# Low-rank expansion products in another order: forward and backward in turn, from opposite halves of the TensorE array

## The chip, the cores and the metric

The kernel runs on one core of one Trainium2 chip. A time is the device time of one execution in microseconds (us); the figure compared is the median over several runs. The engines in this text: TensorE does the matrix products (PE in the profile; PEld is its loading of weights), ScalarE (ACT) and VectorE (DVE) compute elementwise, GpSimd (POOL) gathers and scatters, and SyncE (SP) issues most of the weight transfers. TensorE writes only to PSUM, which has eight banks.

## The reference, cut to what matters

A two-layer backbone works on 384 tokens: 128 context tokens and 256 latent tokens. Each layer multiplies the modulated tokens by an input matrix `w_in`, mixes them in three ways (a two-directional RWKV-7 scan with 6 heads of 64, attention, pooling), projects back, and runs a routed mixture of 16 experts. The part that the change touches is the expansion of the low-rank inputs of the scan. `w_in` gives, among others, `lo_w` and `lo_a`, each with 2 directions x 64 columns. Per direction s:

```python
w_pre = rw_w0 + einsum('blsr,src->blsc', tanh(lo_w), rw_w2)   # r = 64, c = 384
decay = exp(-DECAY_SCALE * sigmoid(w_pre))
a     = sigmoid(rw_a0 + einsum('blsr,src->blsc', lo_a, rw_a2))
```

So each layer has four products (two matrices, two directions) from 64 to 384 columns for all tokens, with a sigmoid behind each.

## The kernel before

Everything is fp32. The 384 tokens are T, a head pair is P = 128 features, and NJ = 3 pairs make the 384 features. A layer is a *front* (products with `w_in`, evacuated by ScalarE), then attention, pooling, the scan, the projection back and the experts. The profile counts two passes, each with its own weight load, for one fp32 product.

The front is written out by hand on each engine in the same order. TensorE takes 41 results one after another into seven PSUM banks in rotation. `front_bank` (L1291) picks bank n % 7 and, from the eighth result on, waits until ScalarE has emptied that bank's former result (`front_cp`). Each finished result raises `front_mm`. ScalarE's `evacuate` (its ACTIVATE is on L1774) waits for `front_mm`, applies a function to the bank, writes SBUF and raises `front_cp`. The eighth bank is left to other work: `rest_rows` (products with a piece of the modulation matrix `w_mod`, L1221) and `rest_turn` (a transpose of their result, L1248), which sit between the front's results.

The order around the change, in both layers: the first three results (L1361; `lo_w`, `lo_a`, `lo_g`), `rest_rows(4)` in layer 0, a feature tile of 8 accumulated products (`feature_tile`, L1308), `lora_out(0)`, `rest_rows(5)`, a feature tile, `rest_turn(5)`, `lora_out(1)`, a transpose of the context keys (L1393), a feature tile, `rest_rows(6)`, and so on to the attention's scores (L903). Six results come from each `lora_out`, results 4 to 9 and 11 to 16 of the front.

The matrices `lora_w2` and `lora_a2` (in the tile `lora_wa`) have the 64 forward rows on partitions 0 to 63 and the 64 backward rows on 64 to 127, and so have `lo_w` and `lo_a`. A product for direction d therefore reads 64 partitions and uses that half of the array's rows, with all 128 columns. Before, `lora_out(d)` makes the six products of one direction (three pairs, two matrices), all in the same half. ScalarE's `lora_out` evacuates in the same order, into `rate` and `b_t`.

VectorE's first use of `rate` is behind result 17 of the front (it waits for 18 evacuations), so behind both calls.

Weights come through a ring of three slots. SP issues their transfers in a fixed order and waits before each for the former user of its slot. Two pieces are halves of 1 MB (L648, L649); the third piece of `w_in` has seven transfers (L660, six of them, and L661). In layer 0 the order is: modulation piece 5 (used by `rest_rows(5)`), third piece of `w_in`, modulation piece 6 (`rest_rows(6)`).

Of the kernel before, what the change touches and what calls it, by code (L numbers as in the profile page):

```python
# [28 lines left out]
T = SEQ + DEC  # L29
NT = T // P  # L30
GRID_W = 64
HD = 64
AH = 6
NJ = AH // 2
# [17 lines left out]
W0, A0, KKP, KAP, RKP, GNG, GNB, PSC, QN, KN, COND, NPAR = 80, 86, 92, 95, 98, 101, 104, 107, 109, 110, 111, 127  # L52
# [68 lines left out]
FRONT = 19 + 12 + 4 + NJ + NJ  # L121
# [89 lines left out]
def build(nc, a, out):  # L211

    y_prompt, y_sample, new_state, new_k, new_v = out
    with ExitStack() as ctx:
# [3 lines left out]
        def sem(name):  # L218
            return ctx.enter_context(nc.semaphore(name))
# [50 lines left out]
        lora_w2, lora_a2 = lora_wa[:, 0:NJ * P], lora_wa[:, NJ * P:2 * NJ * P]  # L270
# [14 lines left out]
        def view(*shape):  # L285
            n = int(np.prod(shape))
            v = region[:, off[0]:off[0] + n]
            off[0] += n
            assert off[0] <= REGION, off[0]
            if len(shape) == 2:  # L290
                v = v.rearrange("p (a b) -> p a b", a=shape[0])
            if len(shape) == 3:
                v = v.rearrange("p (a b c) -> p a b c", a=shape[0], b=shape[1])
            return v
# [5 lines left out]
        b_t = view(2, NJ, T)  # L300
# [32 lines left out]
        lo_w = view(T)  # L333
        lo_a = view(T)
# [12 lines left out]
        rate = view(2, NJ, T)  # L347
# [80 lines left out]
        head_cp, cond_up, front_cp = sem("head_cp"), sem("cond_up"), sem("front_cp")  # L428
# [38 lines left out]
        def tc(t):  # L467
            return slice(t * P, (t + 1) * P)
# [86 lines left out]
        def fresh_pairs(j, which):  # L555

            return psum[:, 2 * j:2 * j + 2, 2 * which * C:2 * (which + 1) * C].rearrange("p e (d n) -> p d e n", d=2)

        def value_bank(j):

            return bank[6 + j % 2]
# [53 lines left out]
        def mod_in_front(l, i):  # L615

            return (0 if l == 0 else MOD_FIRST + TAIL_MODS) <= i < MOD_IN_FRONT[l]
# [265 lines left out]
        def _(pe):  # L883
# [396 lines left out]
            for l in range(DEPTH):  # L1280
# [10 lines left out]
                def front_bank():  # L1291

                    n = FRONT * l + n_front[0]
                    b = n_front[0] % 7
                    if n_front[0] >= 7:
                        pe.wait_ge(front_cp, n - 6)
                    n_front[0] += 1
                    return bank[b]
# [31 lines left out]
                    if mod_in_front(l, i):  # L1330
                        mod_turn(l, i, P)

                def lora_out(d):

                    for j in range(NJ):
                        for w2, lo in ((lora_w2, lo_w), (lora_a2, lo_a)):
                            dst = front_bank()
                            pe.wait_ge(front_cp, FRONT * l + 2)
                            pe.matmul(dst[:, 0:T], w2[d * HD:(d + 1) * HD, tc(j)], lo[d * HD:(d + 1) * HD, :],
                                      start=True, stop=True).then_inc(front_mm, 1)  # L1340

                def rotate(half):
# [42 lines left out]
                rest_turn(4)  # L1385
                pe.wait_ge(small_in, 16 * SMALL * (l + 1))
                lora_out(0)
                rest_rows(5)
                feature_tile(w, 1)
                rest_turn(5)  # L1390
                lora_out(1)
                pe.wait_ge(modt_cp, N_MOD * l + 6)
                pe.transpose(bank[7][:, 0:P], ctx_k[:, :], ident).then_inc(ckt_mm, 1)  # L1393
# [45 lines left out]
                for j in range(NJ):  # L1439
                    dst = front_bank()  # L1440
# [14 lines left out]
                for k in range(4):  # L1455
                    lo = (16, 40)[k // 2]
# [84 lines left out]
                for t in range(NT + 1):  # L1541
                    dst = bank[6][:, NE * t:NE * t + NE]
# [161 lines left out]
        def _(act):  # L1704
            def copy(dst, src):
                return act.activation(dst, src, ACT.Copy)  # L1706
# [28 lines left out]
            def mod_rows(l, i, src=bank[6]):  # L1735
                act.wait_ge(mod_mm, N_MOD * l + i + 1)
                if N_MOD * l + i > 0:
                    act.wait_ge(modt_mm, N_MOD * l + i)
                copy(mod_row[:, :], src[:, 0:P]).then_inc(modr_cp, 1)

            def mod_turned(l, i, lo=0, src=bank[7]):
                act.wait_ge(modt_mm, N_MOD * l + i + 1)
                if l > 0:
                    act.wait_ge(mod_up, l)
                to = 4 * MOD_COLS[i]
                copy(mod_raw[:, to:to + 4, :],
                     src[:, lo:lo + P].rearrange("p (m s) -> p m s", m=4)[:, :, 0:2]).then_inc(modt_cp, 1)
# [17 lines left out]
            def front(l):  # L1765
                def arrived(n):
                    act.wait_ge(front_mm, FRONT * l + n + 1)
                    return bank[n % 7][:, 0:T]

                n = 0  # L1770

                def evacuate(dst, func, **scaled_by):
                    nonlocal n
                    act.activation(dst, arrived(n), func, **scaled_by).then_inc(front_cp, 1)  # L1774
                    n += 1

                def rest_rows(i):

                    if mod_in_front(l, i):
                        mod_rows(l, i, bank[7])  # L1780

                def rest_turned(i):

                    if mod_in_front(l, i):
                        mod_turned(l, i, P)

                def lora_out(d):

                    for j in range(NJ):
                        for dst, col in ((rate, W0), (b_t, A0)):  # L1790
                            evacuate(dst[:, d, j, :], ACT.Sigmoid, bias=par[:, l, col + 3 * d + j:col + 3 * d + j + 1])

                evacuate(lo_w, ACT.Tanh)
                evacuate(lo_a, ACT.Copy)
                evacuate(lo_g, ACT.Sigmoid)
                rest_rows(4)

                evacuate(k_t[:, 0, :], ACT.Copy)
                rest_turned(4)
                lora_out(0)  # L1800
                rest_rows(5)
                evacuate(k_t[:, 1, :], ACT.Copy)
                rest_turned(5)
                lora_out(1)
                act.wait_ge(ckt_mm, l + 1)
                copy(ckt, bank[7][:, 0:P]).then_inc(ckt_cp, 1)
                evacuate(k_t[:, 2, :], ACT.Copy)
                rest_rows(6)

                evacuate(qk[:, 0, :], ACT.Copy)  # L1810
                rest_turned(6)
                for j in range(NJ):
                    evacuate(y_t[:, j, :], ACT.Sqrt)
                rest_rows(7)
                evacuate(qk[:, 1, :], ACT.Copy)
                rest_turned(7)
                evacuate(qk[:, 2, :], ACT.Copy)
                rest_rows(8)
                evacuate(qk[:, 3, :], ACT.Copy)
                rest_turned(8)  # L1820

                evacuate(vp[:, 0, :], ACT.Copy)
                rest_rows(9)
                for m in range(4):
                    evacuate(rs[:, m, :], ACT.Sqrt, bias=eps[:, 0:1], scale=1.0 / HD)
                evacuate(vp[:, 1, :], ACT.Copy)
                rest_turned(9)
                evacuate(vp[:, 2, :], ACT.Copy)
                rest_rows(10)

                evacuate(v_tok[:, 0, :], ACT.Copy)
                rest_turned(10)
                evacuate(v_tok[:, 1, :], ACT.Copy)
                act.wait_ge(khead_mm, l + 1)
                copy(kh_out, bank[7][:, 0:P]).then_inc(kh_cp, 1)
                evacuate(v_tok[:, 2, :], ACT.Copy)

                evacuate(r_t[:, 0, :], ACT.Copy)
                for j in range(NJ):
                    evacuate(v_t[:, j, :], ACT.Copy)  # L1840
                evacuate(r_t[:, 1, :], ACT.Copy)
                rest_rows(11)
                evacuate(r_t[:, 2, :], ACT.Copy)
                rest_turned(11)
# [57 lines left out]
            def rwkv_step(l, s):  # L1902
# [15 lines left out]
                def removals_in(of_step, j):  # L1918

                    act.wait_ge(a_mm, NJ * (l * 3 + of_step) + j + 1)  # L1920
                    act.activation(quads(at_m[:, j]), fresh_pairs(j, 0), ACT.Copy).then_inc(at_cp, 1)
# [199 lines left out]
            for t in range(NT):  # L2121
                act.wait_ge(y_up_s, t + 1)
                dst = y_prompt[0] if t == 0 else y_sample[0, (t - 1) * P:t * P]
# [8 lines left out]
        def _(dve):  # L2132
# [260 lines left out]
            def rwkv_step(l, s):  # L2393
                n = l * 3 + s
                def removals_in(of_step, j):

                    m = NJ * (l * 3 + of_step) + j + 1
                    dve.wait_ge(x_init, m)
                    dve.wait_ge(at_cp, m)
                    dve.copy_predicated(quads(inverse_of(of_step)[:, j]), lev[:, 0, 2:4, :].unsqueeze(2).broadcast_to([P, 2, 2, C]),  # L2400
                                        fresh_pairs(j, 1)).then_inc(at_up, 1)
# [444 lines left out]
```

## Time and profile before

| | |
|---|---|
| time, median of 3 runs | 1097.04 us (1096.77 to 1097.52) |
| profiled execution, first to last instruction | 1098.5 us |
| busy: TensorE, ScalarE, VectorE, GpSimd | 978.4, 331.6, 487.0, 125.4 us |
| granted TensorE clock, mean of the span | 0.960 |
| the 48 passes of the expansion products, L1339 | 16.57 us busy |

The profile is of one execution. Its span is 1.5 us longer than the median of the timed runs. A pass that starts before the former one has ended is counted once in busy time, so a busy time over many passes is shorter than the sum of their durations.

### The profile page before, as it was taken

Reading aid. Unit: us, or ns where it says so; the run is one execution under the profiler, and the core shown is the slowest. Engines: PE = TensorE matmul, PEld = TensorE weight load, DVE = VectorE, ACT = ScalarE, POOL = GpSimd, SP = SyncE. Lnnn points to the kernel's source line nnn. Section 1 sums busy time; section 2 is a strip of 40 time slices with the busy share of each in tenths; the row PEclk is TensorE's granted clock in tenths of the full one; section 3 lists DMA queues with packets and bytes.
Section 4 is the critical chain, followed back from the end, with each engine's and each line's share of the span. In section 5 each row is a group of like instructions: output and inputs, shape, how many; then the busy total and the mean of one; then the engine's idle time right before and its main releaser. Section 6 shows DMA issues by size and latency. Waiting matters only on the chain. (4 is left out here: it accounts for less than half of the span.)

```text
span 1098.5 us, 28631 instructions
## 1 busy us (share of the span) xinstructions
PE 978.4 (89%) x12598; PEld 592.9 (54%) x12598; DVE 487.0 (44%) x1282; ACT 331.6 (30%) x766; POOL 125.4 (11%) x164
## 2 busy tenths in 40 slices
PE   4999998999969999998959999899998899999970
PEld 3866666777844753333247566577776465333320
DVE  0103675355564344332154338654556444433217
ACT  1231116545511222111143311465542032221124
POOL 1300000213000001222100000012300000111110
PEclk9999999999999799999989999999998999999995
DMA  9986655301093377999786664100103673799944
GB/s 349 354 233 215 236 186 207 141 4 50 5 286 135 125 259 282 386 375 370 258 294 193 247 225 167 47 3 4 50 4 108 239 260 121 280 376 387 381 169 163
DMA packets 144600, 224.44 MB, mean 204 GB/s; under 512 B 20732, under 2 KB 98793, under 8 KB 143648
## 3 DMA queue, kind: packets, MB, share of 16 engines
q1 hardware_dynamic: 131744, 185.61, 49.4%
q0 software_dynamic: 10592, 29.64, 7.3%
q10 hardware_dynamic: 2128, 7.21, 1.6%
q8 instruction: 106, 1.74, 0.7%
q14 instruction: 30, 0.25, 0.1%
HBM read 216.73 MB, written 21.14 MB: 217 GB/s over the span
## 5 line engine op out<-in xcount | busy, mean ns | idle before, releaser
L1706 ACT ACTIVATE region<-bank 128x512 f32<-128x512 f32 (+3 forms) x322 | 156.7, 512 | 204.5 <-PE bank L1609 73.8
L1583 PE MATMUL bank<-region 128*32 128x512 f32 x1152 | 171.3, 600 | 8.5 <-issue 5.9
L1583 PEld LDWEIGHTS bank<-region 128*32 128x32 f32 x1152 | 48.4, 111 | 111.6 <-issue 111.6
L1308 PE MATMUL bank<-u,ring 128*128 128x384 f32 x320 | 107.3, 489 | 0.0
L1481 PE MATMUL bank<-ring,u 128*128 128x512 f32 x192 | 86.8, 609 | 7.3 <-DVE u L2546 5.9
L1609 PE MATMUL bank<-ring,region 128*32 128x512 f32 x768 | 87.3, 595 | 1.4 <-ACT region L1706 1.4
L1308 PEld LDWEIGHTS bank<-u,ring 128*128 128x128 f32 x320 | 59.5, 190 | 39.8 <-issue 2.3
L1774 ACT ACTIVATE region<-bank 128x384 f32<-128x384 f32 x50 | 23.7, 491 | 170.9 <-PE bank L1308 98.8
L1481 PEld LDWEIGHTS bank<-ring,u 128*128 128x128 f32 x192 | 36.9, 195 | 53.0 <-issue 44.6
L2679 DVE TENSOR_TENSOR region<-region,bank 128x256 f32<-128x256 f32 x24 | 10.1, 421 | 123.9 <-ACT region L2057 95.1
L1315 PE MATMUL bank<-ring,u 128*128 128x384 f32 x192 | 63.8, 487 | 0.0
L2057 ACT ACTIVATE region<-bank 128x256 f32<-128x256 f32 x24 | 9.2, 384 | 163.9 <-PE bank L1583 163.9
L1583 PE MATMUL bank<-ring,region 128*32 128x512 f32 x384 | 56.5, 594 | 0.0
L1221 PE MATMUL bank<-ring,cond 128*32 128x128 f32 x1408 | 46.3, 287 | 10.6 <-DMA region<-y_rows 10.4
L1221 PEld LDWEIGHTS bank<-ring,cond 128*32 128x32 f32 x1408 | 39.7, 115 | 20.6 <-DMA region<-y_rows 11.3
L2685 DVE COPY region<-bank 128x512 f32<-128x512 f32 x24 | 16.6, 692 | 75.3 <-PE bank L1609 75.3
L1315 PEld LDWEIGHTS bank<-ring,u 128*128 128x128 f32 x192 | 35.7, 190 | 24.7 <-issue 1.9
L1609 PEld LDWEIGHTS bank<-ring,region 128*32 128x32 f32 x768 | 23.1, 109 | 46.5 <-issue 46.1
L2430 DVE COPY_PREDICATED region<-lev,bank 128x256 f32<-128x256 uint8 x60 | 26.9, 450 | 41.7 <-PE bank L1077 41.1
L1077 PE MATMUL bank<-region 64*64 64x64 f32 x1440 | 41.8, 230 | 2.8 <-ACT region L1706 2.7
L844 POOL DMA_INDIRECT region<-u_rows,row_in x22 | 22.7, 1033 | 187.9 <-DVE row_in L2667 172.6
L1077 PEld LDWEIGHTS bank<-region 64*64 64x64 f32 x1440 | 29.3, 133 | 18.3 <-issue 12.1
(328 smaller groups left out, 1555.2 us busy)
## 6 DMA issues: line engine op xcount, KB each, us to landing
ring<-in_w_mod SPq DMA_DIRECT2D x48, 1024.0 KB, 8.5
region<-in_moe_w SPq DMA_DIRECT2D x48, 1024.0 KB, 10.7
ring<-in_moe_w SPq DMA_DIRECT2D x48, 1024.0 KB, 11.9
ring<-in_w_in SPq DMA_DIRECT2D x20, 768.0 KB, 7.3
region<-g_rows POOLq DMA_DIRECT2D x4, 1024.0 KB, 5.3
region<-y_rows SPq DMA_DIRECT2D x4, 1024.0 KB, 8.6
ring<-in_w_in SPq DMA_DIRECT2D x12, 256.0 KB, 5.8
ring<-in_w_out SPq DMA_DIRECT2D x4, 768.0 KB, 7.7
```

The lines of the kernel that those rows point to most:

```text
L844: pool.indirect_dma_start(xg[:, p % GATHERED, :], None, u_rows, bass.IndirectOffsetOnAxis(row_in[:, p:p + 1], 0), bounds_check=T - 1, oob_ ...
L1077: last = pe.matmul(bank[2 * j + e][rows64(p), d * C:(d + 1) * C], ut_m[rows64(e), j, 4 * d + 2 + p, :], ut_m[rows64(e), j, 4 * p + d, :], ...
L1221: last = pe.matmul(dst[CTILE * q:CTILE * (q + 1), 0:P], cond[:, c, :], w[:, c, tc(q)], start=(c == 0), stop=(c == KT - 1))
L1308: last = pe.matmul(dst[:, 0:T], w[:, c, tc(m)], u[:, c, :], start=(c == 0), stop=(c == KT - 1))
L1315: last = pe.matmul(dst[:, 0:NJ * P], u[:, c, tc(t)], w[:, c, :], start=(c == 0), stop=(c == KT - 1))
L1481: last = pe.matmul(proj_bank(t, half)[:, :], mixed[:, c, tc(t)], w[:, c, :], start=(c == NJ), stop=(c == NJ - 1), skip_group_check=True)
L1583: last = pe.matmul(bank[p % 2][cols, :], xs[:, p % 2, c, cols], of[(p * P + CTILE * q) // CAP][:, c, :], start=(c == 0), stop=(c == KT - 1))
L1609: last = pe.matmul(bank[5 + half][cols, :], hid[:, p % 2, f, cols], of[(p * P + CTILE * q) // CAP][:, f, 512 * half:512 * half + 512], sta ...
L1706: return act.activation(dst, src, ACT.Copy)
L1774: act.activation(dst, arrived(n), func, **scaled_by).then_inc(front_cp, 1)
L2430: dve.copy_predicated(quads(inverse_of(s)[:, j]), lev[:, k, 2:4, :].unsqueeze(2).broadcast_to([P, 2, 2, C]), psum[:, 2 * j:2 * j + 2, 0:2 ...
L2685: dve.tensor_copy(ys[:, b, 512:D], bank[6][:, :]).then_inc(ys_cp, 1)
```

## The change

The twelve expansion products of a layer are numbered m = 2 j + which (pair j; which = 0 for the decay's matrix, 1 for the other), for each of the two directions. `lora_out(0)` now takes m = 0, 1, 2 and `lora_out(1)` takes m = 3, 4, 5, and each m is done for d = 0 and then at once for d = 1. Both banks are taken before the first of the two products. The wait for `lo_w` and `lo_a` stands once in front. ScalarE evacuates in the new order. The count of products, banks, evacuations and transfers is the same, and so is their place among the other work.

```diff
+        def lora_pairs(part):
+            return [divmod(m, 2) for m in range(NJ * part, NJ * (part + 1))]
...
-                def lora_out(d):
-                    for j in range(NJ):
-                        for w2, lo in ((lora_w2, lo_w), (lora_a2, lo_a)):
-                            dst = front_bank()
-                            pe.wait_ge(front_cp, FRONT * l + 2)
-                            pe.matmul(dst[:, 0:T], w2[d * HD:(d + 1) * HD, tc(j)], lo[d * HD:(d + 1) * HD, :],
+                def lora_out(part):
+                    pe.wait_ge(front_cp, FRONT * l + 2)
+                    for j, which in lora_pairs(part):
+                        w2, lo = ((lora_w2, lo_w), (lora_a2, lo_a))[which]
+                        dst = [front_bank() for d in range(2)]
+                        for d in range(2):
+                            pe.matmul(dst[d][:, 0:T], w2[d * HD:(d + 1) * HD, tc(j)], lo[d * HD:(d + 1) * HD, :],
                                       start=True, stop=True).then_inc(front_mm, 1)
...
-                def lora_out(d):
-                    for j in range(NJ):
-                        for dst, col in ((rate, W0), (b_t, A0)):
+                def lora_out(part):
+                    for j, which in lora_pairs(part):
+                        dst, col = ((rate, W0), (b_t, A0))[which]
+                        for d in range(2):
                             evacuate(dst[:, d, j, :], ACT.Sigmoid, bias=par[:, l, col + 3 * d + j:col + 3 * d + j + 1])
```

## Rows read from the trace of the kernel before

**Rows 1.** Page: busy time and share; GB/s in 40 slices.
```profile
PE 978.4 (89%) x12598; PEld 592.9 (54%) x12598; DVE 487.0 (44%) x1282; ACT 331.6 (30%) x766; POOL 125.4 (11%) x164
...
GB/s 349 354 233 215 236 186 207 141 4 50 5 286 135 125 259 282 386 375 370 258 294 193 247 225 167 47 3 4 50 4 108 239 260 121 280 376 387 381 169 163
```
**Rows 2.** TensorE's waits, whole span: its line, what released it, us, times, longest.
```profile
PE bank L1271 <- DMA region<-in_k_norm: 11.9, 1, 11.9
PE bank L1221 <- DMA region<-y_rows: 10.4, 1, 10.4
...
PE bank L903 <- ACT region L1855: 4.5, 2, 2.4
```
**Rows 3.** Windows around the four calls, L1339 alone: stretch, length, busy (passes), clock, DMA.
```profile
63.00:67.30 4.30, 4.14 (x12) 2.16 (x12) 1.00 1.25 229
...
605.40:609.80 4.40, 4.14 (x12) 2.16 (x12) 1.00 0.49 184
```
**Rows 4.** Timeline, layer 0's first call and a later feature tile: start, us, engine.
```profile
63.11 4.14 PE L1339 MATMUL bank<-region,lora_wa 64*128 64x384 f32 x12
64.06 3.81 ACT L1774 ACTIVATE region<-bank,par 128x384 f32<-128x384 f32 x6 [0.39 <-PE bank L1339]
67.19 1.96 PE L1221 MATMUL bank<-ring,cond 128*32 128x128 f32 x64
...
78.61 0.33 PE L1393 MATMUL bank<-cst,ctx_k 128*128 128x128 f32 x1
...
84.03 1.95 PE L1221 MATMUL bank<-ring,cond 128*32 128x128 f32 x64
...
100.58 5.33 PE L1308 MATMUL bank<-u,ring 128*128 128x384 f32 x16
```
**Rows 5.** L903 (attention scores), the stretch 176.3 to 176.4: ns min/median/max.
```profile
L903 PEld LDWEIGHTS bank<-region x2: 183/183/183, 176.3 to 176.3; 64*128 64x128 f32 x2
L903 PE MATMUL bank<-region x2: 480/480/480, 176.3 to 176.3; 64*128 64x256 f32 x2
```
**Rows 6.** Timeline: the two passes of rows 5 by themselves, then all eight.
```profile
176.34 0.49 PE L903 MATMUL bank<-region 64*128 64x256 f32 x2
...
176.34 0.92 PE L903 MATMUL bank<-region 64*128 64x256 f32 x8
```
**Rows 7.** Timeline: the pooling products L963, 64 rows and 64 columns.
```profile
198.08 1.51 PE L963 MATMUL bank<-region,pool_w 64*64 64x384 f32 x8
```
**Rows 8.** L1339 and L1338, whole span: ns min/median/max.
```profile
L1339 PEld LDWEIGHTS bank<-region,lora_wa x48: 183/186/189, 63.1 to 608.9; 64*128 64x128 f32 x48
L1339 PE MATMUL bank<-region,lora_wa x48: 480/482/587, 63.1 to 609.2; 64*128 64x384 f32 x48
...
L1338 PEldq EVENT_SEMAPHORE  x20: 51/51/51, 58.1 to 603.1; - x20
```
**Rows 9.** Timeline of SP in layer 0's front: start, us, issues.
```profile
56.27 0.52 SPq L649 DMA_DIRECT2D ring<-in_w_mod  x1
57.78 9.76 SPq L660 DMA_DIRECT2D ring<-in_w_in  x6
67.58 1.12 SPq L661 DMA_DIRECT2D ring<-in_w_in  x1
69.20 0.65 SPq L648 DMA_DIRECT2D ring<-in_w_mod  x1
69.90 1.31 SPq L649 DMA_DIRECT2D ring<-in_w_mod  x1
```
**Rows 10.** L649 in the stretch 56.2 to 56.4: issue to landing.
```profile
DMA to landing us min/median/max: 8.1/8.1/8.1
```
**Rows 11.** L649 in the stretch 69.8 to 70: issue to landing.
```profile
DMA to landing us min/median/max: 9.4/9.4/9.4
```
**Rows 12.** VectorE's longest wait in layer 0's front, 80 to 205 us.
```profile
DVE region L2259 <- ACT region L1774: 34.5, 1, 34.5
```

## The prediction

> **What bounds the kernel now.** I read the page first. TensorE is busy 89% of the span, the next engine 44% [rows 1]; so a pass taken from TensorE can pay, but only where nothing else is waited for. TensorE's waits over the whole span come second. Their largest entries are the start of the kernel and the return of the expert results between the layers [rows 2]; asked for the two fronts alone (57 to 171 us and 587 to 698 us), the view gives no wait on another engine or on a transfer. From the first expansion product to the attention's scores TensorE runs from one piece to the next, and ScalarE, VectorE and SP follow it. VectorE waits 34.5 us for the evacuations behind the two calls [rows 12], so it is late because TensorE is. So the front's length is the sum of TensorE's steps, and what a call loses moves all that is behind it.
>
> Third, the calls themselves. There are four, two in each layer, each of 12 passes and 4.14 us, at the full clock of 2.4 GHz (the first and last of the four in [rows 3]). One pass lasts 0.48 us [rows 8], but 12 of them take 4.14 us, so they start about (4.14 - 0.48) / 11 = 0.333 us apart. A feature tile, whose passes have the same 384 columns but all 128 rows, starts them (5.33 - 0.49) / 15 = 0.323 us apart [rows 4]. Half the rows are idle and the pace is that of a full product: all six products of a call lie in the same half, one behind the other.
>
> **What the change does, part by part.**
>
> *The passes.* Nothing is added or removed: 12 passes a call, 48 in all. What changes is that a product's successor reads the other 64 rows. The nearest row for that is in the same trace and has the very form, 64 rows by 128 columns: the attention's scores, which alternate between the halves and write two banks. In the 0.1 us after 176.3 two passes of 256 columns start, each 0.48 us long [rows 5], and together they take 0.49 us [rows 6]. So they run side by side, and with all 128 output columns each. Eight such passes (four of 256 columns, four of 128, by the order in the code) take 0.92 us [rows 6]. One after another at the pace above, 0.215 us for 256 columns and 0.108 for 128, they would take seven steps and a last pass, about 1.2 + 0.27 = 1.45 us; in pairs two steps of 0.215, one of 0.108 and that last pass, 0.8 us. The row is nearer to pairs by far. With 384 columns the pooling products show the same: 8 passes in 1.51 us [rows 7], four steps of (1.51 - 0.48) / 3 = 0.343 us (the first, longer step is in this mean), where eight steps would take 2.7 us or more.
>
> So a call of 12 passes takes 6 steps. By the full tile's step, 6 x 0.323 = 1.94 us go. By the mean step of the call itself, 6 x 0.333 = 2.00 us. By the pooling row, a call is 5 x 0.343 + 0.48 = 2.20 us, and 4.14 - 2.20 = 1.94 us go. I take 1.94 us, times four calls: **7.8 us**; the upper end is 8.0.
>
> *Two banks first, one wait first.* The first product of a pair now waits until the second one's bank is empty too. The last pair of a second call needs result 9 evacuated. That ends at 64.06 + 3.81 = 67.9 us [rows 4], and the second call would begin at about 72.6 us (74.5 before, [rows 3, 4], less 1.94). The wait costs nothing here; if the cover were gone, it would be one evacuation, 0.58 us, a pair. The separate wait instructions (20 of 51 ns, [rows 8]) become fewer or stay; they ran ahead of the passes without a gap and I put them at nothing both ways, with 12 pairs x 2 x 0.051 = 1.2 us as their price if the passes no longer covered them.
>
> *ScalarE.* Two results come at a time, and six evacuations take 6 x 0.58 = 3.5 us if they don't overlap; TensorE would make them in 2.2 us. ScalarE falls at most 1.3 us behind in a call. Behind the first call it owes TensorE the copy of a modulation row, not needed before a feature tile of 5.3 us has run; behind the second the copy of the turned keys, also a feature tile later [rows 4]. So it hides; uncovered, it would be 1.3 us a call, 5.2 us in all.
>
> *Transfers that TensorE now reaches sooner.* This is where a new wait could come from, in layer 0 only. Modulation piece 5: its second half was issued at 56.27 us and landed 8.1 us later, at 64.4 [rows 9, 10]. TensorE used it at 67.19 [rows 4], and will ask at 65.25: 0.9 us to spare. Modulation piece 6: issued at 69.20 and 69.90, landed at 69.90 + 9.4 = 79.3 us [rows 9, 11]. TensorE used it at 84.03 [rows 4], and with both calls shorter asks at 84.03 - 3.88 = 80.15: 0.85 us to spare even if the issue does not move. SP is held behind its seven transfers until 67.58 + 1.12 = 68.70 us [rows 9] and then by TensorE's use of piece 5, which ends sooner, so the issue moves forward by some 0.5 us. Later transfers of the front are issued when TensorE leaves a slot, so they move with it. Layer 1's piece 5 was issued long before. Cost: nothing, with under 1 us of margin twice.
>
> *Behind the front.* Attention and scan start from the front's results. The experts' weights are mostly idle before them (4, 50 and 5 GB/s in three slices, [rows 1]), so their stream starts from work that has moved too. All 7.8 us should reach the end.
>
> **The sum.** Profiled execution: 1098.5 - 7.8 = 1090.7 us. It stands 1.5 us above the median of the runs, so for the median 1097.0 - 7.8 = **1089.2 us**, 0.7% faster.
>
> *A rule against the change.* The Trainium skill, page "TensorE: Matmul & The Clock Gate", section "Part 3: Packing small matmuls", says that matmuls start and end strictly in program order and that only weight loads are pulled forward. By that rule, with a product's two passes one behind the other, the time would be that of the staggered rival below, 1090.6 us. The two [rows 5, 6] have two passes starting together where the code has whole products in turn, which fits a stagger badly.
>
> **The rivals.**
>
> *Staggered.* If a product's two passes are issued whole before the next product's, the second product's first pass runs beside the first one's second pass, and the chain goes on so: 7 steps a call in place of 6. That leaves 5 x 0.323 x 4 = 6.5 us, 1090.6 us. Against it: two passes start at once at 176.34.
>
> *A weight landing becomes the wait.* If pieces 5 or 6 of layer 0 land 1 to 2 us later than in this execution, or the shift makes them collide, up to the whole of layer 0's 3.9 us is given back: 1089.3 to 1093.1 us. For it: margins of 0.9 us; against it: both were issued by the same releases in the same order, and piece 6 a little sooner.
>
> *No overlap.* Each of these products raises `front_mm`, while in the rows only the last of a group raises a semaphore; if that keeps the halves apart, nothing changes: 1097.0 us. Against it: the raise stands on the pass's end, and in the calls before the passes overlap their successors although every product raises it.
>
> *Slower.* If the halves do not run at once, each switch of half costs. The first pass of a call lasted 587 ns and not 482 [rows 8], 0.105 us more; 24 products x 0.105 = 2.5 us. With an exposed weight load of 0.186 us for each product [rows 8] it is 4.5 us: 1099.5 to 1101.5 us. It decides only where no overlap is had, since a step of 0.323 us saved outweighs 0.186.
>
> **How the numbers follow.** Full overlap carried to the end 0.75, staggered 0.06, landing 0.09, no overlap 0.06, slower 0.04. About 0.2% (2.2 us) is what a measurement of this kernel can tell from no change. The first three are faster by more (0.90); the fourth is the same (0.06). The range: its low end is 8.0 us saved plus the half us that the runs spread about their median and as much again for the clock, 1088.0; its high end takes in the stagger and nearly all of the landing case, 1093.0.
>
> **What would show it.** Each L1339 window holds 12 passes in about 2.2 us, with two starting at a time; the modulation product behind the first call starts near 65.2 us, the attention's scores 3.9 us sooner in layer 0 and 7.8 us sooner in layer 1; no TensorE wait on a transfer in the fronts. I am wrong if a call still takes 4 us, if a wait on the ring appears at L1221 near 65 or 80 us, or if the scores come 7.8 us sooner but the end doesn't.

## The result and the profile after

| | kernel before | changed kernel |
|---|---|---|
| median of the comparison's 20 runs each | 1100.75 us (1094.39 to 1108.42) | 1094.04 us (1085.80 to 1111.65) |
| ratio | | 0.9934, interval 0.9911 to 0.9957 |
| profiled execution, first to last instruction | 1098.5 us | 1089.7 us |
| granted clock, mean of the span | 0.960 | 0.958 |

The changed kernel is faster by 0.66% (0.43 to 0.89%); the forecast was 0.71%. But its median, 1094.04 us, lies above the range that ended at 1093.0: the kernel before has a median of 1100.75 us here, 3.7 us above the three runs that the prediction started from. Those three are the first of the 20; the other 17 have a median of 1101.1 us. The forecast of the time was wrong. The two parts, the gain and the level, have different causes. Ratios, here and below, leave out the runs marked slow (more than 1.5% above the fastest of the same kernel); medians are over all runs.

The changed kernel's line numbers are five higher: L1344 is the expansion products (L1339 before), L1312 the feature tile, L1225 the modulation products, L1252 their transpose, L907 the attention's scores, L1779 the evacuation. Timeline of the changed kernel, layer 0's two calls (start us, us, engine, line, count):

```profile
62.87 2.21 PE L1344 MATMUL bank<-region,lora_wa 64*128 64x384 f32 x12
63.82 2.94 ACT L1779 ACTIVATE region<-bank,par 128x384 f32<-128x384 f32 x6 [0.39 <-PE bank L1344]
65.01 1.95 PE L1225 MATMUL bank<-ring,cond 128*32 128x128 f32 x64
...
72.36 2.21 PE L1344 MATMUL bank<-region,lora_wa 64*128 64x384 f32 x12
...
79.92 1.95 PE L1225 MATMUL bank<-ring,cond 128*32 128x128 f32 x64
```

The same 12 passes take 2.21 us where they took 4.14 [rows 3, 4], and the modulation product starts 2.14 us behind the call's start, before 4.08 us. ScalarE's six evacuations took 2.94 us. The passes of a stretch of 0.1 us at the call's start (ns minimum, median, maximum):

```profile
L1344 PE MATMUL bank<-region,lora_wa x2: 587/588/588, 62.9 to 62.9; 64*128 64x384 f32 x2
```

Two passes begin together, and each lasts 587 or 588 ns, as the first one of a call did before [rows 8]. Layer 1 has the same two calls (2.21 us each).

Where the span's 8.7 us come from is seen when both traces are cut at the same work: the first call of each layer (L1339, L1344) and the first scores of each attention (L903, L907). Windows of the kernel before (stretch, length, TensorE busy and passes, granted clock, share and rate of the transfers):

```profile
0.00:63.11 63.11, 45.70 (x545) 1.00 0.96 341
63.11:172.43 109.32, 108.58 (x753) 1.00 0.61 199
172.43:594.13 421.70, 380.00 (x5535) 0.96 0.61 214
594.13:701.33 107.20, 106.45 (x688) 1.00 0.62 199
701.33:1098.48 397.15, 337.65 (x5079) 0.94 0.50 176
```

And of the changed kernel:

```profile
0.00:62.87 62.87, 45.04 (x545) 1.00 0.97 342
62.87:168.34 105.47, 104.73 (x753) 1.00 0.62 206
168.34:588.13 419.79, 375.47 (x5535) 0.96 0.61 214
588.13:691.22 103.09, 102.52 (x688) 1.00 0.63 206
691.22:1089.74 398.52, 340.39 (x5079) 0.93 0.49 175
```

The second and fourth rows are the fronts: 109.32 to 105.47 and 107.20 to 103.09 us, at full clock in both kernels, 3.9 and 4.1 us. The other three rows hold work that the change does not touch. They went by -0.24, -1.91 and +1.37 us, and the two large ones are those whose granted clock is below 1; there TensorE's busy time changed by -4.53 and +2.74 us with the same number of passes. So of this execution's 8.74 us, 7.96 are the fronts, and the rest is work that the change does not touch.

### The profile page after: what moved, and what is told of

It reads as the page before. It is cut to its first block, busy times and chain, and to the rows that moved or that the text cites. A ratio compares the mean times of both kernels' runs of the same rounds, so it can differ in the third digit from the quotient of the medians.

```text
span 1089.7 us, 28621 instructions
## 1 busy us (share of the span) xinstructions
PE 968.1 (89%) x12598; PEld 587.6 (54%) x12598; DVE 486.9 (45%) x1282; ACT 329.0 (30%) x766; POOL 125.4 (12%) x164
## 4 chain that ended last, share of the span: by engine, by line
PE 40%; DVE 4%; ACT 2%; DMA 2%; issue 2%; SPq 0%; POOLq 0%; DVEq 0%; ACTq 0%
PE bank L1588 8%; PE bank L1312 5%; PE bank L1614 4%; PE bank L1486 4%; PE bank L1319 3%; PE bank L1081 1%; PE bank L1225 1%; PE bank L1071 1%; PE bank L1063 1%; PE bank L1366 1%; DMA region<-y_rows 1%; PE bank L1572 1%; DMA y_rows<-region,row_out 1%; PE bank L1128 1%; ACT region L1711 1%
## 5 line engine op out<-in xcount | busy, mean ns | idle before, releaser
L1312 PE MATMUL bank<-u,ring 128*128 128x384 f32 x320 | 107.3, 490 | 0.0
L1312 PEld LDWEIGHTS bank<-u,ring 128*128 128x128 f32 x320 | 59.6, 190 | 39.8 <-issue 1.9
L1779 ACT ACTIVATE region<-bank 128x384 f32<-128x384 f32 x50 | 23.7, 491 | 169.5 <-PE bank L1312 96.7
L2685 DVE TENSOR_TENSOR region<-region,bank 128x256 f32<-128x256 f32 x24 | 10.1, 422 | 122.7 <-ACT region L2063 93.6
L1225 PE MATMUL bank<-ring,cond 128*32 128x128 f32 x1408 | 45.6, 284 | 11.4 <-DMA region<-y_rows 11.4
L1225 PEld LDWEIGHTS bank<-ring,cond 128*32 128x32 f32 x1408 | 39.1, 114 | 21.3 <-DMA region<-y_rows 12.3
```

Source lines behind the costliest of these rows:

```text
L1225: last = pe.matmul(dst[CTILE * q:CTILE * (q + 1), 0:P], cond[:, c, :], w[:, c, tc(q)], start=(c == 0), stop=(c == KT - 1))
L1312: last = pe.matmul(dst[:, 0:T], w[:, c, tc(m)], u[:, c, :], start=(c == 0), stop=(c == KT - 1))
```

## The experiments

Two questions: what makes the gain (opposite halves, or the fewer and earlier waits), and why the level was missed. My theory: the gain is 24 steps of TensorE in which two halves work at once, and the level of a run hangs on how much of the half clock it gets. Each comparison below is against runs of the kernel before on the same chip. A "front" time below is the time from a layer's first expansion product to its first scores, at full clock in every profile.

**The kernel before, once more** (no edit).

> The kernel before, unchanged, once more. Theory (the absolute level of a run is set by how many stretches at half clock it happens to get, the change by 24 saved steps): ratio 1.000 with an interval of about half a per cent, single times anywhere between 1094 and 1108 us, the mean granted clock falling by about 0.001 for each us more. In the trace the four calls take 4.14 us each, and where its span differs from 1098.5 us the difference arises in stretches at half clock, not in the fronts. Rival (a level that belongs to a chip): all these times close together, with one and the same clock.

Ratio 0.9954 (0.9912 to 0.9995), times 1088.99 to 1107.00 us; over all runs the medians are 1100.07 and 1102.24 us, a ratio of 0.998. An unchanged kernel came out up to half a per cent fast over 12 runs, so a single comparison of this length does not carry a statement below that, and the size of the gain rests on the fronts of the traces and on the fit below. Its windows at the same cuts:

```profile
64.15:173.46 109.31, 108.57 (x753) 1.00 0.62 199
173.46:597.18 423.72, 385.37 (x5535) 0.94 0.61 213
597.18:704.23 107.05, 106.46 (x689) 1.00 0.62 199
704.23:1103.88 399.65, 340.27 (x5079) 0.93 0.49 175
```

The span is 5.4 us longer than in the first profile. The fronts are the same within 0.15 us; the other stretches, at a lower clock, are 2.0 and 2.5 us longer, and the start is 1.0 us longer at full clock. In the two large stretches TensorE's busy time for the same passes is 5.4 and 2.6 us longer, so what lengthened them is slower passes and not longer waits. The rival, one level for one chip, is out: 35 runs of the kernel before on that chip spread from 1093.3 to 1109.6 us, and its medians on three chips were 1102.2, 1103.7 and 1102.3 us.

**The changed kernel, once more** (no edit).

> The changed kernel, unchanged, once more. Theory: ratio 0.993 (7.8 of 1100 us), interval about half a per cent; four calls of 2.2 us; each front 3.9 us shorter than before, and the rest of the span as long as before but for half clock stretches, which may add or take several us in one profile. Rival (the shift by 3.9 us moves the half clock stretches in a systematic way): the changed kernel has a half clock total that differs from that of before in every profile by the same sign, and the ratio stays away from 0.993.

Ratio 0.9905 (0.9871 to 0.9939). Four calls of 2.21 us. From the first call to the scores the layers took 105.8 and 103.2 us. The first is 0.3 us more than in the first profile of this kernel, and the timeline shows why:

```profile
74.91 5.33 PE L1312 MATMUL bank<-u,ring 128*128 128x384 f32 x16
80.52 1.95 PE L1225 MATMUL bank<-ring,cond 128*32 128x128 f32 x64 [0.28 <-DMA ring<-in_w_mod]
```

TensorE came to modulation piece 6 before its weights had landed: a new wait, of 0.28 us here and 0.4 us in the next kernel but one.

**The waits alone**: the order of before, two banks at a time and one wait in front.

```diff
+                    pe.wait_ge(front_cp, FRONT * l + 2)
                     for j in range(NJ):
-                        for w2, lo in ((lora_w2, lo_w), (lora_a2, lo_a)):
-                            dst = front_bank()
-                            pe.wait_ge(front_cp, FRONT * l + 2)
...
+                        dst = [front_bank() for which in range(2)]
+                        for which in range(2):
...
```

> The order of before, with two banks taken ahead of each two products and the one wait in front, as in the changed kernel. Theory (only the opposite halves count): calls of 4.14 us, ratio 1.000. Rival (the waits between products cost 0.05 us each, as much as 1.2 us in all, or keep the products apart): calls of 3.5 to 4.0 us, up to 1.2 us or more off the fronts.

Ratio 0.9973 (0.9942 to 1.0003), four calls:

```profile
55.00:70.00 15.00, 4.14 (x12) 1.00 1.07 256
70.00:80.00 10.00, 4.14 (x12) 1.00 0.75 252
585.00:602.00 17.00, 4.14 (x12) 1.00 1.11 270
602.00:615.00 13.00, 4.14 (x12) 1.00 0.35 134
```

4.14 us to the hundredth, and fronts of 109.3 and 107.1 us as before: the waits are worth nothing, and in the same half the products stay in a row.

**The order alone**: strict turns, with both waits of before ahead of every product.

```diff
-                    pe.wait_ge(front_cp, FRONT * l + 2)
                     for j, which in lora_pairs(part):
...
-                        dst = [front_bank() for d in range(2)]
                         for d in range(2):
...
+                            dst = front_bank()
+                            pe.wait_ge(front_cp, FRONT * l + 2)
...
```

> The order of the changed kernel, with the bank wait and the second wait of before ahead of every single product, so also between the two products of a pair. Theory: the waits are long met and the engine's queue runs ahead, so calls of 2.2 us and ratio 0.993, as in the changed kernel. Rival (a wait between the two keeps the second from starting beside the first): the first passes of a pair start one step or more apart, calls of 2.5 us (staggered) to 4.1 us (no overlap).

Ratio 0.9923 (0.9890 to 0.9957); all four calls take 2.21 us, and the fronts 106.0 (with the 0.4 us of waiting for piece 6) and 103.1 us. A met wait between the two products of a pair does not part them, and neither does the semaphore that each raises. With the run above this gives the whole gain to the order.

**The change in layer 1 only.**

```diff
+        def lora_turns(l, part):
+            if l == 0:
+                return [(j, which, part) for j in range(NJ) for which in range(2)]
+            return [(*divmod(m, 2), d) for m in range(NJ * part, NJ * (part + 1)) for d in range(2)]
...
```

> The change in layer 1 alone; layer 0 keeps the order of before, with two banks taken at a time. Theory (each call is worth 1.94 us by itself): calls of 4.14, 4.14, 2.2, 2.2 us; from the first scores to the end of layer 0 nothing but half clock stretches differs from before; 3.9 us saved, ratio 0.9965. Rival (the margins of the weight transfers in layer 0 or the shift of its later stages give or take something): the two layers are not worth the same, layer 0 less than 3.5 or more than 4.3 us in its front.

Ratio 0.9976 (0.9951 to 1.0000). Calls of 4.14, 4.14, 2.21 and 2.21 us. Layer 1's front takes 103.1 us, as in the changed kernel; layer 0's 109.6 us, as before but for 0.3 us. The calls add up one by one.

**How far ahead the other half is started**: forward, forward, backward, backward, forward, backward in each call.

```diff
-            return [divmod(m, 2) for m in range(NJ * part, NJ * (part + 1))]
+            first, second, third = [divmod(m, 2) for m in range(NJ * part, NJ * (part + 1))]
+            return [(first, 0), (second, 0), (first, 1), (second, 1), (third, 0), (third, 1)]
...
```

> The changed kernel with each call's six products in the order forward, forward, backward, backward, forward, backward. It tells how far the engine starts work of the other half ahead of its turn. Theory (a product starts when its half is free and the products ahead of it have started): a forward product waits for its predecessor in the same half, and holds those behind it, so that two steps of a call are run by one half alone at its start and two at its end; 8 steps in place of 6, calls of about 2.2 + 2 x 0.32 = 2.85 us, gain about 5.2 us in all (ratio 0.995). Rival 1 (each half runs through its own products freely): 6 steps, 2.2 us, ratio 0.993. Rival 2 (pass by pass in strict order): 9 steps or more, 3.2 us and above.

Ratio 0.9940 (0.9904 to 0.9977). My theory fell and rival 1 holds, by the timeline of the call's first 0.1 us and of all its passes:

```profile
62.93 0.60 PE L1343 MATMUL bank<-region,lora_wa 64*128 64x384 f32 x2
...
62.93 2.22 PE L1343 MATMUL bank<-region,lora_wa 64*128 64x384 f32 x12
```

Two passes start at once although the second product of the code is in the first one's half. The trace does not name the halves, but in the calls of before, all in one half, passes start 0.32 us or more apart. So the backward product, third in the code, started beside the first. The fronts took 105.7 and 103.4 us.

The results were still counted in the order of the code, which matters because ScalarE takes the banks in that order and goes by the count alone. The backward product's last pass was over at 63.85 us, but the trace has `front_mm` rise at 63.85 (first forward product), 64.50 (second forward product) and 64.54 us. ScalarE's second evacuation began 0.65 us behind its first, where strict turns have 0.48:

```profile
63.88 0.58 ACT L1778 ACTIVATE region<-bank,par 128x384 f32<-128x384 f32 x1 [0.39 <-PE bank L1343]
...
64.53 0.58 ACT L1778 ACTIVATE region<-bank,par 128x384 f32<-128x384 f32 x1
```

**Three and three**: forward three times, then backward three times (the last line of the diff above in that order).

> The changed kernel with each call's products in the order forward, forward, forward, backward, backward, backward. With forward, forward, backward, backward, forward, backward a call took 2.21 us, as with strict turns. Theory (each half works through its own products, and the engine looks several products ahead): calls of 2.2 us again, the backward passes starting within 0.05 us of the forward ones. Rival (the reach ends at two products): the backward half starts one product later, calls of 2.85 us or more, up to 4.1 us where nothing overlaps.

Ratio 0.9933 (0.9907 to 0.9959). Here the rival holds:

```profile
63.27 0.91 PE L1343 MATMUL bank<-region,lora_wa 64*128 64x384 f32 x2
...
63.27 2.96 PE L1343 MATMUL bank<-region,lora_wa 64*128 64x384 f32 x12
```

2.96 us, eight steps: the first 0.6 us of the call hold two passes one behind the other (0.91 us for both), the backward half began two passes later, beside the second forward product. So in these kernels a product of the other half was started beside one that stands two places ahead of it in the code, and not beside one three places ahead. By length alone I would expect 4 x 0.75 = 3 us less gain than in the changed kernel. The ratios cannot show that; the fronts do, with 107.1 and 105.0 us: 4.5 us shorter than before in all, where the change has 8.0.

**Filling the wait between the layers**, on top of the change: 20 products of 256 columns that nothing reads, ahead of the wait for the expert results.

```diff
                 if l + 1 < DEPTH:
+                    keep_running(bank[7][:, DEC:], 20)
                     pe.wait_ge(fy_in[0], 16 * (l + 1))
```

> The changed kernel, with 20 products of 256 columns into an unread half bank while TensorE waits between the layers for the expert results (about 8.6 us of work at full clock in a wait of some 10 us; they add work that nothing reads). Theory (the half clock stretches follow idle time of TensorE, and they set the level of a run): no stretch at half clock at the modulation product and the first tiles of layer 1 any more, where every profile so far has one of 10 us or more; the modulation product takes 1.96 us and not 3.6, layer 1's first feature tile comes 2 to 4 us sooner relative to the results' arrival, ratio 0.990 to 0.991. Rival 1 (the half clock comes whatever TensorE does): stretch and ratio as in the changed kernel, 0.993. Rival 2 (the filling outlasts the wait): the modulation product starts late by as much, ratio 0.994 or more.

Ratio 0.9937 (0.9902 to 0.9971), which does not tell the two rivals apart; the trace shows rival 2. Windows of one microsecond of that line alone (stretch, length, busy and passes, the same of weight loads, granted clock):

```profile
558.50:559.50 1.00, 1.00 (x4) 0.76 (x3) 0.50 0.91 307
...
561.50:562.50 1.00, 1.00 (x7) 0.87 (x6) 1.00 0.97 365
```

And its timeline:

```profile
557.57 10.67 PE L1257 MATMUL bank<-cst 128*128 128x256 f32 x40 [7.53 <-PEq L617]
568.17 1.95 PE L1225 MATMUL bank<-ring,cond 128*32 128x128 f32 x64
```

TensorE had been idle for 7.53 us behind another wait, began at the half clock (1.2 GHz) and had the full one (2.4 GHz) in the last of these windows. The modulation product then ran in 1.95 us, and in the unfilled kernel in 3.64. But the first expert results had landed at 556.63 + 4.3 = 560.9 us (L727), and the product came at 568.17: the filling outlasted the wait by 7.2 us.

**A short filling**: 5 products in place of 20.

> The changed kernel, with 5 products of 256 columns (not 20) into an unread half bank ahead of the wait between the layers; they add work that nothing reads. With 20 the filling began at half clock, reached full clock after 3.7 us and then outlasted the wait by some 6 us. Theory: 10 passes at half clock end after about 4.2 us, as the expert results arrive, and the modulation product runs at full clock: 1.95 us in place of 3.64, the tiles behind it too, so that layer 1's first turned tile comes 2 to 3 us sooner after the results' arrival than in the changed kernel (8.16 us from the modulation product's start to that tile there, 5.6 here). Ratio to before 0.990 to 0.992. Rival (the results arrive sooner or the clock rises later than the filling ends): part of it is eaten, ratio as in the changed kernel, 0.993.

Ratio 0.9908 (0.9879 to 0.9938). Timeline of the changed kernel, then of this one, at the same place:

```profile
552.63 3.64 PE L1225 MATMUL bank<-ring,cond 128*32 128x128 f32 x64 [11.41 <-DMA region<-y_rows]
...
560.79 1.04 PE L1266 MATMUL bank<-cst,h 128*128 128x128 f32 x8
563.14 1.13 PE L1366 MATMUL bank<-u,ring 128*128 128x128 f32 x8 [1.31 <-ACT u L1760]
```

```profile
548.87 3.98 PE L1257 MATMUL bank<-cst 128*128 128x256 f32 x10 [7.20 <-PEq L617]
552.78 1.95 PE L1225 MATMUL bank<-ring,cond 128*32 128x128 f32 x64
...
559.67 1.11 PE L1266 MATMUL bank<-cst,h 128*128 128x128 f32 x8 [1.18 <-DVE h L2209]
562.08 5.44 PE L1366 MATMUL bank<-u,ring 128*128 128x128 f32 x32 [1.29 <-ACT u L1761]
```

The modulation product is 1.7 us shorter, and layer 1's first tile (L1366) comes 10.51 - 9.30 = 1.2 us sooner behind its start. But the filling outlasted the wait again: the results landed at 551.77 us and the product began 1.0 us later, where in the changed kernel they landed at 552.58 and it began at once. From the landing to the tile it is 10.31 us against 10.56, 0.25 us and not the 2 to 3 that the theory expected; the rival holds. Besides the 1.0 us, TensorE now waits 1.18 us for VectorE, as it did for 1.11 us in the second profile of the kernel before. The median of its 6 runs, 1092.10 us, is the lowest but one of all kernels here, and it beats the kernel before. That it beats the changed kernel is not shown, since 0.25 us is far below what these intervals tell.

**The level.** Each run is listed with its mean granted clock. Over all 92 later runs of the kernel before (80 beside the experiments, 12 of its repetition) time and clock correlate at -0.85. A straight line through these and the changed kernel's 32 runs, with one step for the change, gives 0.8 us less for each 0.001 of clock, 1100.4 us for the kernel before at a clock of 0.957, and a step of **-7.9 us (standard error 0.5)** for the change. The same fit gives -7.7 (0.8) for the order alone, -6.5 (0.8) for two and two, -6.1 (0.8) for three and three, -3.3 (0.7) for layer 1 alone and -1.4 (0.8) for the waits alone. The calls of two and two are as short as the change's, and those of the waits alone as long as before, so the fit's errors are somewhat larger than stated. A correlation does not say which comes first: half clock followed idle time in the filled kernels, so a run with longer waits could have a lower clock for that reason. In the two profiles of the kernel before it was TensorE's busy time that grew, not its waits.

## Why the prediction was wrong

*The step that failed* is the last of the sum, "for the median 1097.0 - 7.8", with the range's term for it, "the half us that the runs spread about their median and as much again for the clock". Three runs within 0.75 us of each other were taken for the kernel's level. In the comparison that level was 1100.75 us; from it the same 7.8 us lead to 1093.0. Of the 80 runs beside the experiments only 1 in 8 is at or below the highest of those three; their median is 1102.8 us, their standard deviation 4.2 us. The prediction gave the clock half a microsecond; in the fit a run is 0.8 us longer for each 0.001 less, over a span of 0.942 to 0.967 seen here. Two signs were there. The profile of before had a mean clock below 1, and I did not ask what a run with more of the half clock would take. And its span of 1098.5 us is longer than the whole time of each of the three runs, though in every later run with both on record the time is 1.7 to 1.9 us longer than the span; by that it belonged to a run of some 1100.3 us (an estimate), and the 1.5 us were no fixed distance. The clocks of the comparison's 20 runs of the kernel before are not on record, so that the clock made these 3.7 us is argued from the other runs and not shown. Why one execution gets more of the half clock than another was not tried.

*The passes*: right. 1.94 us a call was forecast; start to start it is 4.08 - 2.14 = 1.94 us, and 1.93 or 1.94 in all four. The step of 0.323 us from the full tile was better than the call's own mean of 0.333, which contains the longer first step; that step is still there.

*Two banks first, one wait first*: right, nothing, shown by the waits alone (4.14 us).

*ScalarE*: hidden as forecast; six evacuations took 2.94 us, less than the bound of 3.5.

*Transfers that TensorE now reaches sooner*: wrong for piece 6. "The issue moves forward by some 0.5 us" did not come true. SP's seven transfers held it longer, and piece 6's halves were issued later than before [rows 9], not sooner:

```profile
67.57 2.13 SPq L665 DMA_DIRECT2D ring<-in_w_in  x1
69.75 1.05 SPq L652 DMA_DIRECT2D ring<-in_w_mod  x1
70.84 0.51 SPq L653 DMA_DIRECT2D ring<-in_w_mod  x1
```

The seventh transfer kept SP for 2.13 us, not 1.12. The second half landed 8.8 us after its issue, at 79.6 us, and TensorE asked at 79.92: 0.3 us to spare where 0.85 was forecast, and in two other profiles 0.3 and 0.4 us too few, which is the wait near 80 us that the prediction named as a sign of being wrong. The rival named the right piece; its price was a tenth of what it could have been. Why SP was held longer was not tried.

*Behind the front*: right within what two traces can tell. The scores came 4.1 us sooner in layer 0 and 10.1 us sooner in layer 1, where 3.9 and 7.8 were forecast; most of the excess is the 1.9 us of the stretch between. But the untouched stretches changed by as much between two profiles of one kernel as between the two kernels.

*The rivals*: no overlap and slower are out. Staggered is out too, since two passes began together. The rule of the Trainium skill, page "TensorE: Matmul & The Clock Gate", section "Part 3: Packing small matmuls", that matmuls start and end strictly in program order, does not hold for the starts here: in the run of two and two a product of the other half started beside one that the code puts two places ahead of it. The counting of the results kept the code's order.

## What to carry to other kernels

Products that fill only half of the array's rows belong next to products of the other half: 12 passes went from 4.14 to 2.21 us for a change of order alone, and the partner need not be the very next product (two places behind it paired at once; three behind, it began a product later). Count the full-clock steps that are saved in the stage's own rows, and forecast the difference from them. The absolute time of a kernel with stretches at half clock needs its own spread, from many runs or from the clock beside each run. A stage that is shortened eats the margin of the weight transfers in it (0.3 us were left, and 0.3 and 0.4 us were missing in two other profiles), and the queue that issues them does not always move forward with it.

## What the runs showed of the hardware that I had not expected

- One unchanged program on one core took 1089 to 1114 us in 92 runs on three chips, 1089 to 1110 us on one of them, with mean granted clocks of 0.967 to 0.942; in two profiles of it the fronts repeated within 0.2 us.
- The two row halves started their products independently over a short reach: with two forward products ahead, the first backward pass started at once; with three, two passes (0.76 us) later. The semaphore was still raised in the order of the code, 0.69 us after the end of the backward product that had run ahead.
- After 7.5 us of idle time TensorE's 256-column passes came at half clock, 4 in a microsecond, and later in the same row of products at full clock, 6 to 7 in a microsecond.
